# The sample tokens' convolution over past tokens, taken from TensorE and split between VectorE and GpSimd

### What does this kernel compute?

```python
def causal_dwconv(u, buf, w, b):
    '''u: (B, T, C); buf: (B, W-1, C) previous inputs; w: (W, C); b: (C,).'''
    ext = jnp.concatenate([buf.astype(u.dtype), u], axis=1)
    out = lax.conv_general_dilated(ext, w[:, None, :].astype(u.dtype), window_strides=(1,), padding='VALID',
                                   dimension_numbers=('NWC', 'WIO', 'NWC'), feature_group_count=u.shape[-1])
    return out + b, ext[:, -(CONV_WIDTH - 1):]

# in hybrid_layer
u = glu_a * jax.nn.sigmoid(glu_g)
cv, new_buf = causal_dwconv(u, conv_buf, w_dw, b_dw)
cv = jax.nn.silu(layernorm(cv, g_ln, b_ln))
```

### What does the change do?

The products with past tokens leave the matmuls: only the b = 0 matmul on 16 columns is kept. The state is loaded as it lies (`pastc`, f32, two tiles of four channel blocks, 480 columns, each 983 KB), beside the taps by channel (`tapc`). For channel blocks 0 to 3 VectorE makes one instruction for each tap and block, for blocks 4 to 7 GpSimd makes a product (weight broadcast along the columns) and a sum for each tap over all four blocks at once. Each of GpSimd's instructions waits for its one before. The sums `accs` are added to `cv` ahead of the squares. `pastc` lies where `rep` and `wc` lie later, so the first `build_wc` waits for GpSimd's last sum; GpSimd's own list has 12 taps ahead of the load of slab U3 and 18 between it and `move_u(0)`. The loads of `past` (`sbuf`) are gone.

```diff
+    tapc = over(rT0, 66464, "tapc", [128, 8, 30], F32, END)
+    pastc = [over(rT0, 7680 * i, f"pastc{i}", [128, 4, 480], F32, 15360) for i in range(2)]
+    accs = [over(rVM, 16384, "accs0", [128, 4, 64], F32, 17408), over(rT0, 28288, "accs1", [128, 4, 64], F32, 29312)]
+    prod = over(rT0, 29312, "prod", [128, 4, 64], F32, 30336)
...
@@ pe_program, conv
-                pe.wait_ge(*e_sb[k].ge(c))
...
-                        if hf == 0:
-                            ins = pe.matmul(ps_s[:, g * 16:(g + 1) * 16], lhsT=w, rhs=past[k][:, g, 4 - b, :] if b else rep[k][:, g, 132:148], start=(b == 0), stop=(b == 4))
+                        if hf == 0 and b == 0:
+                            pe.matmul(ps_s[:, g * 16:(g + 1) * 16], lhsT=w, rhs=rep[k][:, g, 132:148], start=True, stop=True)
...
@@ dve_program
+            if hf == 0:
+                dve.wait_ge(*e_tapc.ge())
+                dve.wait_ge(*e_pastc.ge())
+                for k in range(30):
+                    n = min(64, 480 - 16 * k)
+                    for c in range(4):
+                        src, w, acc = pastc[0][:, c, 16 * k:16 * k + n], tapc[:, c, k:k + 1], accs[0][:, c, :]
+                        if k == 0:
+                            ins = TSC(out=acc, in0=src, scalar1=w, scalar2=None, op0=ALU.mult)
+                        else:
+                            dve.wait_ge(*v_acc.ge(k - 1, c))
+                            ins = STT(out=acc[:, 0:n], in0=src, scalar=w, in1=acc[:, 0:n], op0=ALU.mult, op1=ALU.add)
+                        ins.then_inc(*v_acc.up(k, c))
...
@@ build_wc
                 if c or hf:
                     dve.wait_ge(*g_conv.ge(*((hf, c - 1, h) if c else (0, 7, h))))
+                else:
+                    dve.wait_ge(*o_acc.ge(29))
...
@@ ahead of the squares
                 dve.wait_ge(*e_cv[c % 4].ge(hf, c))
+                if hf == 0:
+                    dve.wait_ge(*(v_acc.ge(29, c) if c < 4 else o_acc.ge(29)))
+                    t = tokens_s(cv[:, c, :])
+                    TT(out=t, in0=t, in1=accs[c // 4][:, c % 4, :].rearrange("p (o s) -> p o s", o=4), op=ALU.add).then_inc(*v_acc.up("add", c))
+                    dve.wait_ge(*v_acc.ge("add", c))
...
@@ pool_program
+            def past_taps(k0, k1):
+                for k in range(k0, k1):
+                    n = min(64, 480 - 16 * k)
+                    src, w = pastc[1][:, :, 16 * k:16 * k + n], tapc[:, 4:8, k].unsqueeze(2).broadcast_to([128, 4, n])
+                    if k:
+                        pool.wait_ge(*o_acc.ge(k - 1))
+                    pool.tensor_tensor(out=(prod if k else accs[1])[:, :, 0:n], in0=src, in1=w, op=ALU.mult).then_inc(*o_acc.up(*(("prod", k) if k else (0,))))
+                    if k:
+                        pool.wait_ge(*o_acc.ge("prod", k))
+                        pool.tensor_tensor(out=accs[1][:, :, 0:n], in0=accs[1][:, :, 0:n], in1=prod[:, :, 0:n], op=ALU.add).then_inc(*o_acc.up(k))
...
                 load_tap(c)
-                if hf == 0:
-                    load_sb(c)
-                else:
+                if hf:
                     halo_back(c)
+            if hf == 0:
+                pool.wait_ge(*e_tapc.ge())
+                pool.wait_ge(*e_paste.ge())
+                past_taps(0, 12)
             load_slab(at("U3"))
+            if hf == 0:
+                past_taps(12, 30)
             move_u(0)
             move_u(1)
...
@@ sp_program
+        sp.dma_start(out=tapc[:].rearrange("p c k -> p (c k)"), in_=tapc_d).then_inc(*e_tapc.up())
+        sp.wait_ge(*a_enb.ge(0, 1))
+        sp.dma_start(out=pastc[0][:], in_=sconv[0:512, :].rearrange("(c p) t -> p c t", p=128)).then_inc(*e_pastc.up())
+        sp.wait_ge(*a_enb.ge(0, 3))
+        sp.dma_start(out=pastc[1][:], in_=sconv[512:1024, :].rearrange("(c p) t -> p c t", p=128)).then_inc(*e_paste.up())
```

More of the change, by code:

```diff
@@ L86, in build_program @@
     tap_d = dti("tap", [8, 128, 320])
-    sbuf_d = dti("sbuf", [8, 128, 512])
     wup_d = dti("wup", [17, 512])
     cst_d = dti("cst", [128, 32])
+    tapc_d = dti("tapc", [128, 240])
     vec_d = dti("vec", [128, 96])
@@ L205, in build_program @@
     attm = [over(rT0, 26240 + 1024 * i, f"attm{i}", [128, 512], BF16, 28288) for i in range(2)]
-    past = [over(rT0, 28288 + 1024 * i, f"past{i}", [128, 8, 4, 16], BF16, 30336) for i in range(2)]
     tap = [over(rT0, 30336 + 640 * i, f"tap{i}", [128, 20, 2, 8], BF16, 31872) for i in range(2)]
@@ L214, in build_program @@
     CV = [over(rT0, 38528, "cv0", [128, 8, 1152], BF16, 56960), nc.alloc_sbuf_tensor_at("cv1", [128, 8, 1024], BF16, offset=rHA)]
-    halo = over(rT0, 65152, "halo", [128, 8, 8, 4], BF16, END)
+    tapc = over(rT0, 66464, "tapc", [128, 8, 30], F32, END)
+    pastc = [over(rT0, 7680 * i, f"pastc{i}", [128, 4, 480], F32, 15360) for i in range(2)]
+    accs = [over(rVM, 16384, "accs0", [128, 4, 64], F32, 17408), over(rT0, 28288, "accs1", [128, 4, 64], F32, 29312)]
+    prod = over(rT0, 29312, "prod", [128, 4, 64], F32, 30336)
+    halo = over(rT0, 65152, "halo", [128, 8, 8, 4], BF16, 66456)
     qpad = over(rT0, 56960, "qpad", [128, 4, 512], BF16, 61056)
@@ L246, in build_program @@
     e_tap = [dsig(f"d_tap{i}") for i in range(2)]
-    e_sb = [dsig(f"d_sb{i}") for i in range(2)]
     e_cv = [dsig(f"d_cv{i}") for i in range(4)]
@@ L251, in build_program @@
     g_row = sig("mm_row")
-    e_pT, e_css, e_csu, e_gsp = [dsig("d_" + n) for n in ("pT", "css", "csu", "gsp")]
+    e_pT, e_css, e_csu, e_gsp, e_tapc, e_pastc, e_paste = [dsig("d_" + n) for n in ("pT", "css", "csu", "gsp", "tapc", "pastc", "paste")]
+    v_acc, o_acc = sig("v_acc"), sig("o_acc")
     g_h, g_r, g_V, g_z, g_K, g_Q, g_kdT, g_za = [sig("mm_" + n) for n in ("h", "r", "V", "z", "K", "Q", "kdT", "za")]
@@ L1441, in pool_program @@
                     load_tap(j + 2)
-                    if hf == 0:
-                        load_sb(j + 2)
                     move_u(j + 2)
@@ L1698 @@
     tap = np.ascontiguousarray(tap.transpose(3, 6, 0, 5, 1, 4, 2).reshape(8, 128, 320))
+    tapc = np.ascontiguousarray(f(w_dw)[0][0:30].reshape(30, 8, 128).transpose(2, 1, 0).reshape(128, 240))
     if _NC is None:
@@ L1706 @@
         sl = slice(c * NSEQ_S, (c + 1) * NSEQ_S)
-        past = np.zeros((32, NSEQ_S, D), np.float32)
-        past[2:] = state_conv[0, sl].transpose(1, 0, 2)
-        past = past.reshape(4, 8, NSEQ_S, 8, 8, 16).transpose(3, 5, 1, 4, 0, 2).reshape(8, 128, 512)
         in_maps.append({
@@ L1716 @@
             "sconv": np.ascontiguousarray(state_conv[0, sl].transpose(2, 1, 0).reshape(D, 480)),
-            "sbuf": np.ascontiguousarray(past), "tap": tap,
+            "tap": tap, "tapc": tapc,
             "wslab": wslab, "wpe": wpe, "con": con, "wup": wup, "cst": cst, "vec": vec, "row": np.ascontiguousarray(row),
```

### Where does the old version spend its time?

The page is one execution under the profiler, slowest core; times in us unless marked ns, Lnnn a source line. Parts: engine busy times, 40 slices in busy tenths (PEclk is TensorE's granted clock), DMA queues, the critical chain, the costliest instruction groups (busy, mean ns, idle before and its releaser), DMA issues.

```text
span 860.7 us, 17040 instructions; the slowest of 8 cores (858.3 to 860.7 us)
## 1 busy us (share of the span) xinstructions
PE 831.9 (97%) x5832; PEld 472.9 (55%) x5832; DVE 504.4 (59%) x836; ACT 404.2 (47%) x824; POOL 215.6 (25%) x369
## 2 busy tenths in 40 slices
PE   4899999999999999999999999999999999999995
PEld 1446667777765666665444444456665444444542
DVE  3768304766648543664588592276784764336577
ACT  2485444556758404432356644346675840120244
POOL 2610105555320202110176001156542000000032
PEclk9999999999999999999999999999999999999998
DMA  8875723566575798958434869676667339949113
GB/s 208 174 120 98 116 53 56 99 117 111 102 105 103 137 204 156 216 149 207 70 123 141 172 159 216 159 145 104 130 116 167 77 54 190 242 151 154 43 50 147
DMA packets 52727, 114.92 MB, mean 134 GB/s; under 512 B 26066, under 2 KB 30290, under 8 KB 46755
## 3 DMA queue, kind: packets, MB, share of 16 engines
q0 software_dynamic: 18448, 63.49, 45.8%
q1 hardware_dynamic: 34196, 50.35, 18.6%
HBM read 145.96 MB, written 19.65 MB: 192 GB/s over the span
## 4 chain that ended last, share of the span: by engine, by line
PE 91%; DVE 3%; issue 2%; DMA 2%; ACT 1%; POOL 1%; SPq 0%; DVEq 0%; ACTq 0%; POOLq 0%
PE ps L324 51%; PE ps L347 18%; PE ps L335 7%; PE ps L427 5%; PE pst L374 2%; DMA xa<-x_p 2%; PE ps L723 1%; PE ps L626 1%; PE ps L576 1%; PE ps L596 1%; PE ps L595 1%; PE ps L450 1%; PE ps L356 0%; PE ps L398 0%; PE pst L408 0%
## 5 line engine op out<-in xcount | busy, mean ns | idle before, releaser
L324 PE MATMUL ps<-hA,slab 128*128 128x384 bf16 (+1 forms) x1344 | 211.5, 317 | 2.1 <-ACT zr L924 1.4
L324 PE MATMUL ps<-hB,slab 128*128 128x512 bf16 x896 | 198.4, 379 | 0.0
L324 PEld LDWEIGHTS ps<-hA,slab 128*128 128x128 bf16 x1344 | 129.9, 98 | 76.6 <-issue 3.8
L324 PEld LDWEIGHTS ps<-hB,slab 128*128 128x128 bf16 x896 | 86.5, 98 | 102.0 <-issue 2.5
L1343 POOL DMA_DIRECT2D slab<-wslab x52 | 31.0, 600 | 285.6 <-PE ps L324 167.7
L1419 POOL DMA_DIRECT2D rep<-ur x128 | 67.2, 561 | 91.9 <-DVE ur L1153 43.9
L1151 DVE TENSOR_TENSOR ur<-sg,ps 128x384 bf16<-128x384 bf16 (+2 forms) x40 | 23.2, 581 | 83.7 <-PE ps L324 83.7
L347 PE MATMUL ps<-slab,x1T 128*128 128x512 bf16 x256 | 58.5, 379 | 0.0
L324 PE MATMUL ps<-za,slab 128*128 128x384 bf16 (+2 forms) x320 | 58.3, 342 | 0.0
L937 ACT ACTIVATE gT<-ps 128x384 bf16<-128x384 f32 (+2 forms) x40 | 20.7, 521 | 79.2 <-PE ps L324 79.1
L347 PE MATMUL ps<-slab,mT 128*128 128x512 bf16 x256 | 57.5, 379 | 0.2 <-DVE mT L1277 0.2
(11 more groups left out here) (189 smaller groups left out, 1315.9 us busy)
## 6 DMA issues: line engine op xcount, KB each, us to landing
slab<-wslab POOLq DMA_DIRECT2D x46, 1024.0 KB, 13.9
xt<-x_p SPq DMA_DIRECT2D x16, 512.0 KB, 13.8
S0f<-sgla SPq DMA_DIRECT2D x16, 512.0 KB, 13.0
gss<-S0f SPq DMA_DIRECT2D x16, 512.0 KB, 7.7
y_p<-xt SPq DMA_DIRECT2D x15, 512.0 KB, 2.6
xa<-x_p SPq DMA_DIRECT2D x8, 512.0 KB, 15.7
S0b<-sgla POOLq DMA_DIRECT2D x16, 256.0 KB, 7.8
xb<-x_p SPq DMA_DIRECT2D x8, 512.0 KB, 14.8
```

The lines of the kernel that those rows point to most:

```text
L324: ins = pe.matmul(p[:, 0:n], lhsT=sl[:, k * 512 + off:k * 512 + off + 128], rhs=src[:, k, c0:c0 + n], start=(k == 0), stop=(k == 7))
```

### What were the times without the change?

| | before |
|---|---|
| median of 3 runs | 861.51 us (860.9 to 861.81) |
| profiled execution | 861.76 us, span of the slowest core 860.7 us |
| spans of the 8 cores | 858.3 to 860.7 us |
| PE (TensorE matmuls) busy | 831.9 us, 97% |
| PEld (weight loads) busy | 472.9 us, 55% |
| DVE (VectorE) busy | 504.4 us, 59% |
| ACT (ScalarE) busy | 404.2 us, 47% |
| POOL (GpSimd) busy | 215.6 us, 25% |
| chain of waits that ended last | 91% on PE |
| granted TensorE clock, mean of each core | 0.996 to 0.998 |

### What did the forecast say?

The prediction took TensorE to bound the convolution stage: a 14 us stand less 7 us for removed matmuls gave +7 us, so 868.5 us, range 859 to 877, with slower at 0.82.

### Faster or slower?

Run time went up by 0.79%.

The kernel with the change takes 867.46 us in the median (867.07 to 872.12), against 861.51 us for the one before (860.66 to 861.81) beside it: a ratio of 1.0079, 95% interval 1.0063 to 1.0096. It is slower by about 6 us. Medians are over all executions, ratios and their intervals over the fast ones alone (those in which no die was slowed), so that a ratio is not exactly the quotient of two medians. The spans of the profiled execution are 864.3 to 866.0 us.

What follows compares the result with a forecast made beforehand.

Steps and rivals of the forecast that it cites:

- The convolution is bound by TensorE, and the removal of 256 small matmuls gives about 7 us: First half's convolution: TensorE busy without a gap; removing 256 16-column matmuls at 0.027 us each saves about 7 us.
- VectorE's 120 instructions fit its idle stretch and cost nothing: Before the first convolution: VectorE's 120 small products and sums fall into its idle 95.7 to 129.4 us, costing nothing.
- GpSimd's 59 dependent instructions take about 54 us: GpSimd's past taps: 59 instructions at 0.91 us (0.70 plus 0.21 wait), 54 us, from near 98 to near 152.
- TensorE stands 14 us, because `rep` comes late, and the first convolution starts near 158 us: Before the first convolution: u's copy into rep waits for GpSimd, so the start moves from 144 to 158, costing 14 us.
- The chain that the prediction priced: GpSimd's taps end near 152, then rep's copy takes 4.2 us to issue and some 2 to land; convolution near 158.
- A fall of TensorE's clock adds 1 or 2 us: After TensorE's stand before the first convolution: a fall of its clock could add 1 or 2 us.
- The sum: Whole kernel: +14 us of TensorE's stand less 7 us of removed matmuls gives +7 us.
- The other side: GpSimd under 0.45 us an instruction ends near 137, so no stand and 7 us saved: 854.5 us; faster given 0.13.

### Why the time came out right while steps to it did not hold

**Main cause.** The change makes the kernel slower because GpSimd's 59 instructions on the past taps hold TensorE up for longer than the removed matmuls gave back, and they do it in two ways. By themselves they delay the copy of u into `rep`: with VectorE's taps left out the kernel took 863.37 us, against 855.86 with both engines' taps left out, 7.5 us that use up the gain of 5.8. And they hold up VectorE: its 116 instructions with two SBUF tensor inputs take 50.1 us beside GpSimd's sums and products and 22.95 us without them. They end at 145.2 us, the product u(0) is made at 145.39 instead of 129.42, and TensorE stands 10.7 us in the projection for the PSUM bank that u(0) holds. With VectorE's part in place the kernel took 867.46 us, 4.1 more than without it. With only GpSimd's taps left out it took 855.74 us, against 861.65 for the kernel before: VectorE's instructions cost nothing when GpSimd is quiet.

**The convolution is bound by TensorE, and the removal of 256 small matmuls gives about 7 us: right, near 6.5.** The first convolution started at 144.13 us before and the fourth at 181.98, 12.62 us apiece. After, the starts at 155.78 and 167.59 are 11.81 apart. Eight times 0.81 is 6.5 us. With past taps left out on both engines the kernel took 855.86 us, 5.8 less than before.

**VectorE's 120 instructions fit its idle stretch and cost nothing: this is the step that failed.** The prediction counted the idle 33.7 us and priced the instructions as if VectorE were alone. Alone they do fit: 22.95 us, with 9.7 us to spare. Beside GpSimd they take 50.1, and that cost the kernel 4.1 us. Two observations carry the cause. VectorE's instructions come in pairs, and a pair starts when one of GpSimd's ends (VectorE's starts at 98.65 and 99.59, GpSimd's ends at 98.65 and 99.58). And when GpSimd was given memsets of like length, which read nothing, VectorE was back at 22.95 us. The Trainium skill, in "SBUF — State Buffer" under "Who interferes with whom", says that a VectorE instruction with two SBUF inputs contends with a GpSimd instruction that reads SBUF and not with one that only writes it; these runs agree, 50.1 us against 22.95. It calls the shared ports an exclusive lock; that fits VectorE's gaps of 0.50 and 0.60 us here. The second instruction of a pair (98.85 to 98.98) lies inside the record of GpSimd's next one (98.79 to 99.58), so the records do not show a clean alternation; what lets two go is open.

**GpSimd's 59 dependent instructions take about 54 us: right in kind, 50 measured.** In the changed kernel they ran from 95.4 to 145.7 us, 0.85 apiece, and 0.80 with VectorE's part left out, where 0.91 was forecast. The estimate took 0.21 us between dependent instructions, from small ones; here the gaps in the record are 0.14. The last six work on fewer columns. They also began at 95.4 and not near 98, as the loads of `past` ahead of them are gone.

**TensorE stands 14 us, because `rep` comes late, and the first convolution starts near 158 us: the size held, the reason did not.** It started at 155.8. The traces start about 2 us apart, so count from VectorE's `qpad` copies in each: the first convolution moved from 144.13 - 94.17 = 49.96 to 155.78 - 92.82 = 62.96, or 13.0 us. But the wait was VectorE's lateness one step earlier. The chain that the prediction priced exists under it: with VectorE's taps left out, TensorE stood 5.8 us for the copy into `rep`, and the kernel took 863.37 us. That is 1.7 us over the 861.65 of the kernel before (ratio 1.0014, 0.9997 to 1.0030), not 6. The chain was overpriced: GpSimd's list ended at 142.3 us and not 152.

**A fall of TensorE's clock adds 1 or 2 us: right, 2.** In the stand of 10.7 us the granted clock fell from 1.00 to 0.50, and the 16 matmuls behind it took 4.5 us (146.03 to 150.56), where in the kernel before 24 of the same projection took 3.7. Of the 13.0 us, 10.7 are the stand and 2.3 are left for this. With VectorE's taps left out the stand was 5.8 us, and the clock fell in it too: the first convolution took 4.4 us instead of the 2.5 (142.44 to 144.90) that it took with GpSimd's taps left out.

**The sum.** 13.0 - 6.5 = 6.5 us; the medians give 6.0 and the interval of the ratio 5.4 to 8.3. The forecast of 868.5 came from a stand of 14 and a gain of 7. That it met the time is luck: a GpSimd chain priced 10 us too late stood in for a lock on VectorE that was not priced. That both engines' lists end within 0.5 us of each other is not a second piece of luck. VectorE gets two instructions off for each one of GpSimd's, and it has 116 against 58, so the length of GpSimd's list sets when VectorE is done.

**The other side.** The prediction's way to a faster kernel was a GpSimd under 0.45 us an instruction. An instruction on 256 columns took 0.62 to 0.79 us, so that way was not open. With GpSimd's taps left out, and the sums of half the channels incomplete, the kernel was faster than before by a ratio of 0.9925 (0.9897 to 0.9953). Whether the same taps can be placed so that neither engine waits was not tried.

### What carries over to other kernels?

Before work goes to two engines at once, ask what they share and not only whether each has room: VectorE's idle 33.7 us was room for 23 us of work alone and not for the same work beside GpSimd. An engine that works in order holds up everything behind its new work, so look in its list for what comes next (here u(0), and the copy into `rep`) and when TensorE will ask for it: GpSimd's late copy alone cost 7.5 us, more than the 5.8 that the removed matmuls gave. And a sum can meet the time with a wrong term in it: take one engine's part away at a time and see which wait stays.

### What was not expected of the hardware?

- VectorE's instruction with two SBUF inputs of 64 f32 columns: 0.20 us from one to the next alone or beside GpSimd's memsets (22.95 us for 116), 0.43 beside GpSimd's products and sums (50.08 for 116). GpSimd is slowed much less, from 1.63 to 1.76 us a tap.
- The pace is two of VectorE's short instructions for each one of GpSimd's (98.65 and 98.85, then 99.59 and 99.78), so the slowed engine's time follows from the other's count of instructions.
- In a stand of 5.8 us TensorE's granted clock fell to 0.50. It was still 0.50 in the 4 us of work that followed (148.8 to 153), and 0.67 in the mean of 153 to 155 us.
